# Index key pages fetched by indirect DMAs, and the sampled rows' scoring and top-k put ahead of the prompt's

### What is the reference?

```python
def indexer_scores(iq, iw, ik):      # 8 index heads of 64
    ...
    # relu of the dots, weighted by head and summed
    jnp.einsum('bths,bth->bts', jax.nn.relu(dots), iw.astype(jnp.float32) * (IDX_HEADS ** -0.5))

def select_keys(scores, q_pos, n_keys, k_sel):
    adm = jnp.arange(n_keys)[None, None, :] <= q_pos[None, :, None]
    _, idx = lax.top_k(jnp.where(adm, scores, NEG), k_sel)     # k_sel is 256 here
    return idx

def sparse_attn_sample(q, k_new, v_new, iq, iw, ik_new, cache_k, cache_v, cache_idx_k, layer, page_table, rel_bias):
    ...
    ik_past = cache_idx_k[layer, page_table].reshape(db, past, IDX_DIM)
    ik_all = jnp.concatenate([ik_past, ik_new.astype(ik_past.dtype)], axis=1)
    q_pos = past + jnp.arange(t)
    idx = select_keys(indexer_scores(iq, iw, ik_all), q_pos, n_keys, k_sel)
    ...
    # gather the 256 picked rows of cache_k and cache_v through the page table, then softmax and sum

def reference(...):
    ua, va, q, k, v, iq, iw, ik = split_projection(rmsnorm(hp, norm1_g[l]), w_in[l])
    a_out, _ = chunk_mlp_mix(ua, va, w_s[l], b_s[l])
    b_out = sparse_attn_prompt(q, k, v, iq, iw, ik, rel_bias)  # the same choice of 256 keys, per prompt row
    hp = hp + jnp.einsum('bte,ed->btd', jnp.concatenate([a_out, b_out], axis=-1), w_o[l])
    f, conv_p = conv_ffn(rmsnorm(hp, norm2_g[l]), ...)
    ...
    # and the same for the sampled rows
```

### What does the change do?

The sampled tile is turned and projected first (small and iq), its own-key scores are made, and then come the 16 page units; between the first eight the prompt's x tiles are turned, between the last eight their "small" projections stand. The pages come by 32 indirect DMAs that GpSimd issues, four units ahead, by block numbers that one small product with a constant matrix makes from the page table. The sampled rows' top-k and picks then run on VectorE ahead of the prompt's index scores and top-k; beside them iq, q, k and v are projected. The prompt's index dots are made during the chunk va, which now comes before ua, and after the picks have been turned.

```diff
 CHUNKS = [("small", 6 * W, H + HD), ("iq", 5 * W, W), ("q", 2 * W, W), ("k", 3 * W, W), ("v", 4 * W, W),
-          ("ua", 0, W), ("va", W, W)]
+          ("va", W, W), ("ua", 0, W)]
...
-        ikc = view("ikc", 2048).rearrange("p (s j e d) -> p s j e d", s=2, e=2, d=HD)
-        ikcT = view("ikc", 2048, 2048).rearrange("p (s n) -> p s n", s=2)
+        ikc = view("qT", 4096).rearrange("p (s e j d) -> p s e j d", s=4, e=2, d=HD)
+        ikcT = view("kT", 2048).rearrange("p (s n) -> p s n", s=2)
...
+        x_order = [NT] + list(range(NT))
+        x_at = {t: j for j, t in enumerate(x_order)}
+        order = [(0, NT), (1, NT)] + [(c, t) for c in (0, 1) for t in range(NT)]
+        order += [(c, t) for c in range(2, len(CHUNKS)) for t in range(TILES)]
+        item_at = {job: n for n, job in enumerate(order)}
+        n_of = lambda c, t: item_at[(c, t)]
+        after_chunk = [1 + max(n for n, (k, _) in enumerate(order) if k == c) for c in range(len(CHUNKS))]
+        tjob = [job for job in order if job[0] < 4]
+        tjob.insert(2, ("dup", NT))
         tjob_at = {job: i for i, job in enumerate(tjob)}
         zstores = {}
...
+        SMALL = range(2, 2 + NT)
+        score_at = {t: j for j, t in enumerate([NT] + list(range(2, NT)))}
+        SCORED = len(score_at) * H
...
+            sp.dma_start(pages_in[0:8, :].rearrange("a (b q) -> a b q", b=SB),
+                         io["page_table"].rearrange("b (q a) -> a b q", a=8), allow_slow_non_contiguous=True).then_inc(s_pt, 16)
+            sp.dma_start(spread[0:8, :], io["c_spread"]).then_inc(s_pt, 16)
+            sp.dma_start(within, io["c_within"]).then_inc(s_pt, 16)
...
+            load_w(0)
+            load_w(1)
...
-            def load_index_pages(it, half, first=False):
-
-                for slot in range(2):
-                    for e in range(2):
-                        for j, page in enumerate(page_numbers(sp, it * (2 * NPAGES) + ((slot - 8 * half) * NPAGES + e * 16 + half * 8), 8)):
-                            if not first and (e, j) == (0, 0):
-                                sp.wait_ge(s_ct, it * 2 + (slot - 1))
-                            sp.dma_start(ikc[:, slot, j, e, :],
-                                         io["cache_idx_k"][0, bass.ds(page, 1), :, :].rearrange("a p d -> (a p) d")).then_inc(s_ikc[slot], 16)
-
-            load_index_pages(0, 0, True)
-            load_w(3)
-            with sp.Fori(1, 4) as it:
-                load_index_pages(it, 0)
-            with sp.Fori(4, 6) as it:
-                load_index_pages(it, 1)
...
+            sp.wait_ge(s_list, 1)
+            sp.dma_start(val_b[0:SROWS, :], val[SROWS:P, :]).then_inc(s_move, 16)
+            sp.dma_start(pos_b[0:SROWS, :], pos[SROWS:P, :]).then_inc(s_move, 16)
+            sp.wait_ge(s_pick, 1)
+            sp.dma_start(dist_dram, turn_f[0:SROWS, :]).then_inc(s_di, 16)
+            load_w(6)
...
+            def load_index_pages(un):
+
+                half, b = divmod(un, SB)
+                if un >= 4:
+                    pool.wait_ge(s_ct, un - 3)
+                for e in range(2):
+                    col = 4 * b + 2 * e + half
+                    pool.indirect_dma_start(out=ikc[:, un % 4, e].rearrange("p j d -> p (j d)"), out_offset=None,
+                                            in_=io["cache_idx_k"][0].rearrange("n (g j) d -> (n g) (j d)", j=8),
+                                            in_offset=bass.IndirectOffsetOnAxis(ap=block_of[:, col:col + 1], axis=0)).then_inc(s_ikc[un % 4], 16)
+
+            for j, t in enumerate(x_order):
+                pool.wait_ge(s_ssq, j + 1)
                 root(ssq, rstd, t)
+                if j == 0:
+                    pool.wait_ge(s_front, BLOCKS)
+                    for un in range(4):
+                        load_index_pages(un)
+                if j >= 2:
+                    load_index_pages(j + 2)
...
+            pool.wait_ge(s_scm, len(score_at))
+            for t in range(TILES):
+                r = rows_of(t)
+                if t == 4:
                     pool.wait_ge(s_wse, 1)
                     link(nc.gpsimd.affine_select(out=wsT, in_=wsT, compare_op=ALU.is_ge, fill=0.0, base=0,
                                                  pattern=[[0, H], [1, P]], channel_multiplier=-1))
                     nc.gpsimd.memset(wsd, 0.0).then_inc(s_wsc, 1)
-            for t in range(TILES):
-                r = rows_of(t)
-                pool.wait_ge(s_z, n_of(6, t) + 1)
+                pool.wait_ge(s_z, n_of(5, t) + 1)
...
-            run_items(range(2 * TILES), evacuate, evacuate_t, index_relus)
-            turn_last(2 * TILES - 1, evacuate_t)
-            index_relus(NT - 1)
+            run_items(range(2), evacuate, evacuate_t)
+            turn_last(1, evacuate_t)
             index_relus(NT)
-            m = (NT - 1) * H
-            act.wait_ge(s_sc, m)
+            act.wait_ge(s_sc, H)
...
+                if un < 8:
+                    if un + 3 < TILES:
+                        act.wait_ge(s_xTp, un + 1)
+                        act.dma_start(xring[:, un % 3, :], io["x_prompt"][0, (un + 2) * P:(un + 3) * P, :]).then_inc(s_x[un % 3], 16)
+                    if 2 < un + 2 < TILES:
+                        square(un + 2)
+                else:
+                    run_items(range(un - 6, un - 5), evacuate, evacuate_t)
+            run_items(range(SMALL[-1] + 1, after_chunk[4]), evacuate, evacuate_t)
+            run_items(range(after_chunk[4], after_chunk[5]), evacuate, evacuate_t, index_relus)
+            run_items(range(after_chunk[5], after_chunk[5] + 3), evacuate, evacuate_t)
             act.wait_ge(s_wsp, 1)
             nc.scalar.activation(wsT.rearrange("p h t -> p (h t)"), ps[:, 0:2, :].rearrange("p a n -> p (a n)"), ACT.Copy).then_inc(s_wse, 1)
-            run_items(range(AFTER, len(order)), evacuate, evacuate_t)
+            run_items(range(after_chunk[5] + 3, len(order)), evacuate, evacuate_t)
...
+            scale(0)
+            dve.wait_ge(s_pt, 48)
+            nc.vector.tensor_copy(pages_f[0:8, :], pages_in[0:8, :]).then_inc(s_front, 1)
+            gain(0)
+            dve.wait_ge(s_cps, 2)
+            nc.vector.tensor_scalar(block_of, ps[:, 3, 0:4 * SB], 16.0, within, ALU.mult, ALU.add).then_inc(s_front, 1)
+            scale(1)
...
-            for i in range(2, NT + 1):
-                index_scores(i)
-            prompt_topk(range(2, NT))
-
+            index_scores(NT)
+            for j in range(1, TILES):
+                if j + 1 < TILES:
+                    scale(j + 1)
+                gain(j)
 
             dve.wait_ge(s_tod, 16)
             dve.wait_ge(s_scn, 16)
...
-            own_hits = prod[rows, 0:ST * P].rearrange("p (t n) -> p t n", t=ST)
-            dve.wait_ge(s_mm, 7 * TILES)
+            own_hits = scd[rows, 0:ST * P].rearrange("p (t n) -> p t n", t=ST)
...
             nc.vector.drain().then_inc(s_nmT, 1)
+
+            for i in range(2, NT):
+                index_scores(i)
+            prompt_topk(range(2, NT))
 
             def sampled_bias():
...
+            def turn_x(j):
+                r = rows_of(x_order[j])
+                pe.wait_ge(s_xn, j + 1)
+                if j:
+                    pe.wait_ge(s_tev, tjob_at[("dup", NT)] + 1)
+                    pe.wait_ge(s_xT, j)
                 for c in range(KD):
-                    o = ps[:, 2 * (t % 2) + c // 4, (c % 4) * P:(c % 4) * P + r]
-                    ins = nc.tensor.transpose(o, xring[0:r, t % 3, c * P:(c + 1) * P], ident[0:r, 0:r])
+                    o = ps[:, (6 if j else 0) + c // 4, (c % 4) * P:(c % 4) * P + r]
+                    ins = nc.tensor.transpose(o, xring[0:r, j % 3, c * P:(c + 1) * P], ident[0:r, 0:r])
                 ins.then_inc(s_xTp, 1)
+
+            turn_x(0)
+            pe.wait_ge(s_front, PAGES)
+            nc.tensor.matmul(ps[:, 3, 0:4 * SB], spread[0:8, :], pages_f[0:8, :], start=True, stop=True).then_inc(s_cps, 1)
...
-            run_items(range(TILES + 1), project_tile, transpose_z)
+            run_items(range(2), project_tile, transpose_z)
...
+            pe.wait_ge(s_front, HEAD_SUMS)
+            pe.wait_ge(s_front, BY_DISTANCE)
             index_dots(NT)
-            m = (NT - 1) * H
-            pe.wait_ge(s_tev, 2 * TILES + 1)
+            pe.wait_ge(s_tev, tjob_at[("dup", NT)] + 1)
 
             def turn_index_pages(un):
...
+                slot = un % 4
+                pe.wait_ge(s_ikc[slot], 32 * (un // 4 + 1))
+                pe.wait_ge(*((s_cT, un) if un else (s_relu, H)))
+                for e in range(2):
+                    for i in range(4):
+                        ins = nc.tensor.transpose(ps[:, e, i * P:(i + 1) * P],
+                                                  ikc[:, slot, e, 2 * i:2 * i + 2, :].rearrange("p j d -> p (j d)"), ident)
...
+                if un:
+                    pe.wait_ge(s_cr, 2 * un)
+                for j, e in ((0, 0), (1, 1), (0, 1), (1, 0)):
```

(150 more changed lines are left out.)

100 lines of the change are left out of this document (19 added, 81 removed).

### Where does the old version spend its time?

How to read it: one execution, slowest core, us unless ns; L and a number is a source line. 1 busy time by engine, 2 the same in 40 slices (tenths; PEclk the granted TensorE clock), 3 DMA queues, 4 the chain that set the end, 5 groups by cost and what they waited for, 6 DMA issues and landing times.

```text
span 2271.2 us, 23503 instructions
## 1 busy us (share of the span) xinstructions
PE 1855.6 (82%) x7856; PEld 1296.9 (57%) x7856; DVE 1291.8 (57%) x1803; ACT 546.4 (24%) x908; POOL 438.4 (19%) x556
## 2 busy tenths in 40 slices
PE   5998999999820008787867887899999999899997
PEld 5544444444310006564542323899999999887865
DVE  2047999999999976888872013333332333344444
ACT  2144222210110002232320112332332332233333
POOL 2000000002810005554545770000000000000000
PEclk6899999999965557787878998899999999999999
DMA  3201123131000026555549771111111111334433
GB/s 126 59 0 51 37 50 97 57 89 17 3 0 0 0 60 194 165 168 161 170 131 299 229 226 52 38 46 46 37 47 46 44 49 37 143 130 124 157 115 112
DMA packets 154702, 205.07 MB, mean 90 GB/s; under 512 B 57331, under 2 KB 105820, under 8 KB 154496
## 3 DMA queue, kind: packets, MB, share of 16 engines
q1 hardware_dynamic: 131376, 131.10, 19.0%
q0 software_dynamic: 22240, 72.12, 10.7%
q10 hardware_dynamic: 1024, 1.05, 0.1%
HBM read 187.26 MB, written 16.80 MB: 90 GB/s over the span
## 4 chain that ended last, share of the span: by engine, by line
PE 55%; DVE 30%; POOL 5%; issue 4%; ACT 2%; DMA 2%; DVEq 2%; SPq 1%; ACTq 0%; POOLq 0%
PE ps L1725 23%; PE ps L1756 12%; DVE arena L1167 7%; DVE arena L1164 6%; POOL arena L801 4%; PE ps L1460 4%; PE ps L1603 4%; DVE arena L1185 3%; DVE arena L1188 3%; DVE arena L1183 3%; PE ps L1622 3%; DVE arena L1258 2%; PE ps L1639 2%; PE ps L1495 2%; PE ps L1609 2%
## 5 line engine op out<-in xcount | busy, mean ns | idle before, releaser
L1725 PE MATMUL ps<-hT_part,ffn_weight_parts 128*128 128x364 f32 (+1 forms) x3168 | 529.9, 330 | 4.7 <-DVE ffn_weight_parts L1373 4.7
L1725 PEld LDWEIGHTS ps<-hT_part,ffn_weight_parts 128*128 128x128 f32 x3168 | 529.6, 189 | 4.9 <-issue 4.9
L1460 PE MATMUL ps<-arena 128*128 128x512 f32 (+3 forms) x1008 | 411.3, 570 | 6.8 <-ACT arena L891 3.6
L1460 PEld LDWEIGHTS ps<-arena 128*128 128x128 f32 (+1 forms) x1008 | 188.5, 205 | 218.1 <-issue 217.9
L1756 PE MATMUL ps<-w_down_parts,gated_parts 128*128 128x512 f32 (+1 forms) x1188 | 277.0, 396 | 15.0 <-DVE arena L1426 9.1
L1756 PEld LDWEIGHTS ps<-w_down_parts,gated_parts 128*128 128x128 f32 (+1 forms) x1188 | 220.3, 186 | 71.4 <-issue 16.0
L801 POOL DMA_INDIRECT arena<-in_cache_k,arena x128 | 164.2, 1283 | 356.8 <-DVE arena L1235 211.3
L1412 DVE TENSOR_TENSOR w_down_parts<-arena,w_down_parts 128x1024 fp32r<-128x1024 f32 x66 | 80.9, 1225 | 160.6 <-ACT gated_parts L1079 160.6
L1579 PE MATMUL ps<-arena 64*128 64x64 f32 x4 | 0.7, 325 | 204.0 <-DVE arena L1233 204.0
L1167 DVE MATCH_REPLACE8 arena<-arena 128x384 f32<-128x384 f32 (+2 forms) x192 | 165.7, 876 | 0.0
L1164 DVE MAX8 arena<-arena 128x8 f32<-128x384 f32 (+2 forms) x192 | 155.5, 879 | 9.9 <-issue 9.8
(11 more groups left out here) (236 smaller groups left out, 2206.6 us busy)
## 6 DMA issues: line engine op xcount, KB each, us to landing
arena<-in_w_down SPq DMA_DIRECT2D x66, 512.0 KB, 3.6
arena<-sampled_queries SPq DMA_DIRECT2D x64, 256.0 KB, 3.6
arena<-in_w_in SPq DMA_DIRECT2D x6, 2048.0 KB, 8.0
arena<-in_w_gate SPq DMA_DIRECT2D x22, 512.0 KB, 3.8
arena<-in_w_up SPq DMA_DIRECT2D x22, 512.0 KB, 3.8
arena<-in_cache_idx_k SPq DMA_DIRECT2D x256, 32.0 KB, 1.7
arena<-in_x_prompt SPq DMA_DIRECT2D x8, 512.0 KB, 4.7
arena<-in_w_o SPq DMA_DIRECT2D x2, 2048.0 KB, 14.8
```

What stands on the lines that cost most here:

```text
L1460: ins = nc.tensor.matmul(ps[0:r, bank_of(n), 0:width], xT[:, k, t * P:t * P + r], w[:, k, :], start=(k == 0), stop=(k == KD - 1))
L1725: ins = nc.tensor.matmul(ps[:, 3 * w + g, 0:e - a], w_parts[w][:, i, k * P:(k + 1) * P], hT[j][k][:, a:e], start=(k + n == 0), stop=(k + n ...
```

### How fast was the old version?

| what | value |
|---|---|
| time, median of 3 runs (lowest to highest) | 2275.02 us (2273.69 to 2275.46) |
| the profiled execution's own time, and its span | 2272.99 us, 2271.2 us |
| busy: PE, DVE, ACT, POOL | 1855.6, 1291.8, 546.4, 438.4 us |
| chain that ended last, by engine | PE 55%, DVE 30%, POOL 5%, issue 4% |
| first index projection of a prompt tile starts (PE) | 71.30 us |
| first index dots start (PE) | 115.38 us |
| prompt's top-k, first round to last | 207 to 543 us |
| last transfer of the sampled rows' lists ahead of the picks starts | 801.96 us |
| last distance load lands, bias step starts (DVE) | 853.11 us |
| first key product of the loop (DVE) | 870.83 us |
| feed-forward's first product starts (PE) | 1433.27 us |

### Faster or slower?

The edit cost 2.2% of the run time.

The changed kernel takes 2325.39 us (2324.55 to 2327.26), the kernel before 2275.24 us beside it: a ratio of 1.0223, with a 95% interval of 1.0205 to 1.0241. It is 50 us slower. The profiled execution's span is 2325.5 us after 2271.2 us.

What follows compares the result with a forecast made beforehand. VectorE's idle time ahead of the attention loop bounds it: picks end at 520 us, index scores take 107, prompt's top-k ends at 963, first key product at 981 instead of 871, 110 later: 2385 us, 8 in 10 between 2345 and 2412.

Steps and rivals of the forecast that it cites:

- The frame: Ahead of the attention loop: VectorE's stages only swap order, none gets shorter, so its idle time ahead of and between them counts.
- The index-score term: Between picks and prompt's top-k: dots 84 us with projection tiles between, behind three va tiles of about 7.6 us, some 107 us.
- the page stage's size: Ahead of the sampled top-k: 16 page units, about 150 us from near 65 us, so that top-k starts near 215 us.
- the sampled top-k and the picks: On VectorE after the page units: top-k from near 215 to 474 us, picks done at about 520 us.
- The start of 65 us: On TensorE: the page units start near 65 us, when the sampled tile has been projected.
- The other side: Ahead of the loop: page stage done near 150 us, index scores 46 us, time about 2265 us; chance of faster 0.07.

### Why was the prediction right in direction and wrong in size?

**The main cause.** The kernel lost 50 us because the change put the prompt's index scores by themselves on VectorE's path, between the sampled rows' picks and the prompt's top-k, where TensorE runs eight va projection tiles ahead of and between the dots that they need. VectorE spends 117.7 us there for 45 us of work, while the front, which this work left, idles almost as long as before (129.9 us after 137.8 us). With all dots made ahead of the va tiles, and nothing else changed, this stage took 77.0 us and the kernel 2292.7 us: 33 of the 50 us came back. For the rest the cause is read from the idle times; no run put the scores back into the front.

**The frame was right.** It said that VectorE's work ahead of the attention loop stays the same and that only its idle time counts. In the traces the work was 672.4 us before and 670.9 us after; the idle time grew from 198.4 to 253.7 us, and the first key product of the loop came 53.8 us later.

**The index-score term was about right.** It was forecast at 107 us, from dots with projection tiles between them and three va tiles ahead, and took 117.7 us.

**The step that failed is the page stage's size.** The forecast let the sampled top-k start near 215 us: page units from 65 us on, 16 of some 9.4 us. It started at 153.2 us: units from 34.3 us on, 7.4 us each. This one term was 62 us too large, 31 us by the start and 31 us by the units, and the predicted 2385 us was 59.6 us too high. The other misses nearly cancel, by luck: the sampled top-k and the picks took 297 us where 305 were set, the index scores 117.7 us where 107 were.

The start of 65 us is near where the kernel before projects the sampled tile, as the last of nine:

```profile
68.92 2.18 PE L1460 MATMUL ps<-arena 128*64 128x72 f32 x16
```

In the changed kernel only this tile has to be turned and projected ahead of the pages, in two products of 64 rows (9.8 us for both). A unit was priced at 6.5 us with its wait for ScalarE, and the work behind it at 2.5 to 3.5 us. Turning an x tile takes 1.04 us at full clock and a small projection 1.90 us, and a unit with one of them behind it 5.5 or 6.4 us in all. That the mean is 7.4 us comes from what the forecast didn't have: two longer waits of TensorE (5.3 and 6.1 us) and stretches at half the clock (0.89 over the whole stage).

**A unit's own dots also got cheaper, which the forecast didn't see.** The eight dot instructions of a page unit took 1.93 us before and 1.09 us after, at the same full clock. Before, two neighbouring products on different halves of the array wrote to one bank of PSUM; the change orders them so that they write to two. The Trainium skill, page TensorEngine Tiling (Array Packing), section Restrictions and Gotchas, states that different row tiles cannot access the same PSUM bank at the same time; the 1.93 and 1.09 us agree with that, though no run here changed the order alone.

**The other side.** The forecast's way to a faster kernel needed the page stage to be done near 150 us and the index scores to run at VectorE's pace, 46 us. The first came true (153.2 us). The second did not: the stage had 72.5 us of idle time. The forecast put this case at about 2265 us; its own terms add up to 2259 us.

**What stayed open of the rest.** With the dots ahead the kernel was still 0.67% slower than before. In that run the dots took 2.03 us for a group that takes 1.29 us at full clock, because TensorE was granted half its clock, 1.2 instead of 2.4 GHz, for the first 50 us of the stage. Its first key product came 12.9 us later than before, and the loop took 5.8 us longer, with a granted clock of 0.50 in its first 20 us where the kernels before and after have 0.70 and 0.69. Filling TensorE's idle time ahead of the dots with five or six va tiles didn't keep the clock up: with six, it stood at 1.00 when the dots began and at 0.50 from 454 to 508 us, and the kernel took 2285.1 us. From the groups' durations in the changed kernel, nearly all at full clock (6.5 + 7.0 + 8.3 + 9.6 + 10.9 + 12.1 us), the stage would take 54 us, an estimate that no run reached. The va tiles between the dots cost waiting, and they may have given some of it back, since the clock stood at 0.93 to 1.00 with them; no run separates the two. What makes the clock fall under dots in one place and not in another stays open.

**The page loads' landing is not the cause of the loss.** In the changed kernel no wait of TensorE in the page stage ended with a page's landing. Its longer waits there (5.3 and 6.1 us) go back to an x tile that took 15.45 us to land and to 9.5 us in GpSimd's queue at the end of a root step. Both were gone when the 1.5 MB bias store, issued just before, was moved behind the x tiles. That moved the conflict to the page loads, and the first key product came 3.5 us earlier in all. No run put the old page loads back, so what the indirect form alone is worth is not shown.

### What carries over to other kernels?

Swapping the order of two stages on the engine that sets the end gained nothing here by itself; add up that engine's idle time stage by stage, and see which work is no longer hidden behind which. Try producer work that an engine waits for (here the dots) ahead of work that it doesn't wait for (here the va tiles), but measure it, as the work in between may have held TensorE's clock up. When a front is rebuilt, price it from what the new order needs first, not from when the old one was done.

### What did the runs show of the hardware that was not expected?

- The granted clock fell under work with hardly a pause: dots of 64 rows, with waits of 0.2 to 0.6 us for ScalarE between them, began at 1.00 and ran at 0.50 from 454 to 508 us, while full 128-row projection tiles, begun after 43 us without work, ran at 0.52 up to 456 us and at 1.00 from there. Dots of the same kind ran at 1.00 all through the same scores in the kernel before. The Trainium skill, page TensorE: Matmul & The Clock Gate, Part 1, says that the gate has two states and is set by how busy TensorE was of late. The two levels seen here agree; that TensorE had half the clock for 54 us while it worked on dots doesn't follow from that sentence, and the measurement stands.
- Loads landed late beside one large store: an x tile of 512 KB took 15.45 us beside the 1.5 MB bias store, and the median of six such tiles was 8.8 us, against 3.4 us with the store moved behind them. The Trainium skill, page Trainium Kernel Development and Optimization, Key Constraints, says that the SP, ACT and POOL queues run on the same 16 DMA engines and interleave; this agrees, and the late landing moved from x to the pages when the store was moved.
- A drain at the end of GpSimd's root step, behind two indirect DMAs, took 9.5 us in one place, some 28 us after the store was issued, and 0.2 to 2.5 us in the others. With the store moved, VectorE's longest wait for that queue fell from 11.6 to 4.7 us. That the indirect DMAs hold the drain up is argued from the order in the queue, not shown by a run.
